# Block 2's 68 key and weight columns computed with the rows turned round, three of four rows ahead in the MLP's second products, and block 2's product parts, chunks and gates made at another place

**Profile.** The page is one execution under the profiler, slowest core; times in us unless marked ns, Lnnn a source line. Parts: engine busy times, 40 slices in busy tenths (PEclk is TensorE's granted clock), DMA queues, the critical chain, the costliest instruction groups (busy, mean ns, idle before and its releaser), DMA issues. The chain is left out here.

```text
span 3994.7 us, 48828 instructions
## 1 busy us (share of the span) xinstructions
PE 3677.9 (92%) x20616; PEld 2954.7 (74%) x20616; DVE 1655.1 (41%) x2996; ACT 1071.2 (27%) x1995; POOL 675.7 (17%) x580
## 2 busy tenths in 40 slices
PE   6999988879988998998999999999989998899999
PEld 3486555549876756666788888888877886687789
DVE  1002445855147858832433333334544435313431
ACT  3001223233143333233332111113333232141330
POOL 0000000002121101103521111113321112121352
PEclk8999989988888999999999999999999999999999
DMA  6111000021100111113421111111111111021242
GB/s 227 32 32 64 11 21 1 1 98 54 49 22 25 40 32 54 56 49 106 151 77 43 53 43 44 52 43 59 49 35 53 43 45 46 28 59 51 88 157 101
DMA packets 228891, 229.09 MB, mean 57 GB/s; under 512 B 11696, under 2 KB 185920, under 8 KB 228544
## 3 DMA queue, kind: packets, MB, share of 16 engines
q1 hardware_dynamic: 214848, 200.79, 16.3%
q10 hardware_dynamic: 13824, 25.17, 1.7%
HBM read 188.18 MB, written 37.75 MB: 57 GB/s over the span
## 5 line engine op out<-in xcount | busy, mean ns | idle before, releaser
L356 PE MATMUL pg<-t,t 128*128 128x256 f32 (+1 forms) x7896 | 1486.3, 343 | 60.8 <-ACT t L765 16.1
L356 PEld LDWEIGHTS pg<-t,t 128*128 128x128 f32 x7896 | 1192.5, 193 | 269.7 <-issue 77.9
L356 PE MATMUL pg<-t 128*128 128x256 f32 (+4 forms) x5506 | 1197.3, 372 | 63.4 <-POOL t L2971 18.8
L356 PEld LDWEIGHTS pg<-t 128*128 128x128 f32 (+2 forms) x5506 | 846.3, 193 | 273.9 <-issue 147.5
L522 POOL TENSOR_TENSOR t<-t,t 128x1024 fp32r<-128x1024 f32 x136 | 322.4, 2380 | 1171.7 <-ACT t L514 1171.7
L356 PEld LDWEIGHTS po<-t 128*128 128x128 f32 (+2 forms) x2694 | 365.2, 193 | 69.3 <-issue 31.2
L356 PE MATMUL po<-t 128*128 128x64 f32 (+5 forms) x2694 | 392.4, 296 | 9.1 <-DVE t L1337 8.9
L368 PE MATMUL pg<-t 128*128 128x128 f32 x1160 | 190.6, 298 | 143.0 <-DVE t L2330 22.7
L368 PEld LDWEIGHTS pg<-t 128*128 128x128 f32 x1160 | 146.5, 152 | 229.6 <-issue 103.9
L356 PE MATMUL po<-t,t 128*128 128x512 f32 (+2 forms) x1512 | 299.6, 349 | 2.2 <-DVE t L843 1.3
L356 PEld LDWEIGHTS po<-t,t 128*128 128x128 f32 (+1 forms) x1512 | 235.7, 190 | 44.3 <-issue 7.7
(11 more groups left out here) (384 smaller groups left out, 2693.3 us busy)
## 6 DMA issues: line engine op xcount, KB each, us to landing
t<-in_w_in_dram SPq DMA_DIRECT2D x100, 512.0 KB, 4.1
t<-in_w_ff_dram SPq DMA_DIRECT2D x32, 1024.0 KB, 5.3
gates_between<-t ACTq DMA_DIRECT2D x96, 256.0 KB, 2.0
t<-gates_between SPq DMA_DIRECT2D x96, 256.0 KB, 2.7
t<-in_w_in_dram SPq DMA_DIRECT2D x15, 1024.0 KB, 5.3
t<-in_w_ada_dram SPq DMA_DIRECT2D x12, 1024.0 KB, 6.1
t<-in_x_dram SPq DMA_DIRECT2D x16, 512.0 KB, 8.6
x_between<-t SPq DMA_DIRECT2D x16, 512.0 KB, 2.6
```

Of the source, the lines that this page charges most:

```text
L356: ins = T.e.matmul(out, a, b, start=start and i == 0, stop=stop and i == n - 1, skip_group_check=True)
```

**Timings so far.**

| what | value |
|---|---|
| time, median of 3 executions | 4020.43 us (3997.14 to 4022.35) |
| the profiled execution, its own time | 3995.97 us |
| its span in the profile | 3994.7 us |
| TensorE matmuls busy | 3677.9 us (92%), 20616 instructions |
| VectorE busy | 1655.1 us (41%) |
| ScalarE busy | 1071.2 us (27%) |
| GpSimd busy | 675.7 us (17%) |
| mean granted TensorE clock | 0.957 of full speed |

**Computes.**

```python
h = rms_norm(x, attn_norm_g)
(a_q, a_k, a_v, i_q, i_k, i_w, b_uv, c_q, c_k, c_v, gates) = split_cols(h @ w_in)
y_a = dsa_attention(a_q, a_k, a_v, i_q, layer_norm(i_k, ...), i_w)   # top-256 keys chosen by an index score
u, v = jnp.split(jax.nn.gelu(b_uv), 2, axis=-1)
y_b = chunked_sgu(u, v, ...)
y_c = diff_attention(c_q, c_k, c_v, lam, ...)
g = jax.nn.sigmoid(gates).reshape(bsz, seq, 3, D_MODEL)
merged = g[:, :, 0] * (y_a @ w_branch_a) + g[:, :, 1] * (y_b @ w_branch_b) + g[:, :, 2] * (y_c @ w_branch_c)
x = x + merged @ w_out
h2 = rms_norm(x, mlp_norm_g)
x = x + jnp.square(jax.nn.relu(h2 @ w_ff1)) @ w_ff2
x = rms_norm(x, final_norm_g)
```

**Modification.**

- The 68 key columns: the weights' 68 columns are now the stationary operand and 512 rows stream past them, so the result is 68 partitions by 512 columns, twice. ScalarE copies it to SBUF, and TensorE transposes it into tiles of 128 rows by 68. The first half's products are made two slices at a time beside the norm's last four rounds. The second half's transposes stand in the middle of the next section ("iq").
- MLP second products: the first three tiles' products over slices 0 to 2 are made ahead of the first wait for slice 3.
- Block 2's branch products: the high and low parts of the first two branches in order (y_b and y_c) are made between the two attentions, in the mixing, by ScalarE and GpSimd (before: after the mixing, and the second branch's low parts by VectorE). The ring of gate buffers has five in place of four, begins with those that are free early, each waits for its own last users, and chunks of weights are asked for after the third gate load.

```diff
@@ -711,15 +711,22 @@
     def gate(self, g):
         return self.gate_src(self.order[g // 8], g % 8)
 
-    def parts(self, y, low, high):
-
-        self.y, self.low, self.high = y, low, high
-
-    def sum(self, p, m, bufs):
-
-        self.m, self.bufs = m, bufs
+    def parts(self, y, low, high, ahead=1):
+        self.y, self.low, self.high, self.ahead = y, low, high, ahead
+    def rest_there(self, n, k):
+        return self.s_rest.at(n * self.kt + k + 1) if n < self.ahead else self.s_parts.at((n - self.ahead) * self.kt + k + 1)
+    def sum(self, p, m, bufs, more=()):
+        self.m, self.bufs = m, [b for b, _ in more] + bufs
+        self.free = [events for _, events in more] + [[self.t_out[48 - len(bufs) + q]] for q in range(len(bufs))]
         self.begin, self.first = p.ends(), len(p.chunks) - len(p.announced)
-        self.t_in = [p.expect(f"gate_in_{i % len(bufs)}") for i in range(48)]
+        self.t_in = [p.expect(f"gate_in_{i % len(self.bufs)}") for i in range(48)]
         self.s_gate, self.s_sum = p.sig("gate"), p.sig("branch_added")
         self.added, n = {}, 0
         for i, piece in enumerate(self.pieces):
@@ -782,10 +789,10 @@
             yield
 
 
-def pool_first_rest(B, G, rows):
-    br = B.order[0]
+def pool_first_rest(B, G, rows, n=0):
+    br = B.order[n]
     for k in rows:
-        G.wait_ge(*B.s_high.at(k + 1))
+        G.wait_ge(*B.s_high.at(n * B.kt + k + 1))
         G.e.tensor_tensor(B.low[br][k], B.y[br][k], B.high[br][k].bitcast(F32), ALU.subtract).then_inc(*G.give(B.s_rest))
     yield
 
@@ -795,7 +802,7 @@
         ch, br, h, c = B.pieces[i]
         n, hs, u = B.order.index(br), slice(h * 512, h * 512 + 512), B.U[i]
         for k in ks:
-            T.wait_ge(*(B.s_parts.at((n - 1) * B.kt + k + 1) if n else B.s_rest.at(k + 1)))
+            T.wait_ge(*B.rest_there(n, k))
             ins = three(T, u.x[:, :], (w.block(p.high, k, c), w.block(p.low, k, c)),
                         (B.high[br][k][:, hs], B.low[br][k][:, hs]), k == 0, k == B.kt - 1)
         return ins
@@ -834,7 +841,7 @@
             V.wait_ge(*B.s_mhigh.at(B.whole.index(i) + 1))
             v.tensor_tensor(B.of(B.mlow, i), B.of(B.m, i), B.of(B.mhigh, i).bitcast(F32), ALU.subtract
                             ).then_inc(*V.give(B.s_mparts))
-    for k in range(B.kt):
+    for k in range(B.kt if B.ahead == 1 else 0):
         left(1, k)
     for i, (ch, br, h, c) in enumerate(B.pieces):
         u, b = B.U[i], B.bufs[i % len(B.bufs)]
@@ -890,11 +897,11 @@
         SP.wait_ge(*B.t_out[j])
         if i >= n:
             SP.wait_ge(*(B.s_sum.at(B.added[i - n]) if i - n in B.added else B.U[i - n].free))
-        elif i < len(B.outs):
-            SP.wait_ge(*B.t_out[48 - len(B.outs) + i])
         else:
-            SP.all_of(B.begin)
+            SP.all_of(B.free[i])
         SP.e.dma_start(B.bufs[i % n], p.gd[j]).then_inc(B.t_in[i][0], 16)
+        if i == 2:
+            p.sp_chunks(B.first + 4)
         if i % per == per - 1:
             now = B.first + i // per
             upto = p.nloaded
@@ -1712,16 +1719,17 @@
     lane = p.lanes[0]
     ki = p.ki = Keys(p, s)
     pe_add_out(p, o, lane["T"], lambda t: N.round(t, pe_norm, p, lane["T"]))
-    N.finish(pe_norm, p, lane["T"], beside=lambda t: pe_keys(p, ki, N, t, lane["T"]))
-    for t in range(4, NT):
-        pe_keys(p, ki, N, t, lane["T"])
+    N.finish(pe_norm, p, lane["T"], beside=lambda i: pe_keys(p, ki, N, 0, range(2 * i, 2 * i + 2), lane["T"]))
+    pe_keys_turned(p, ki, 0, lane["T"])
+    pe_keys(p, ki, N, 1, range(KT), lane["T"])
     p.use_slots()
     for src, kt, cols in first2(p):
         p.announce(src, kt, cols)
     dve_add_out(p, o, lane["V"], lambda t: N.round(t, dve_norm, p, lane["V"]))
     N.finish(dve_norm, p, lane["V"])
     act_add_out(p, o, lane["A"], lambda t: N.round(t, act_norm, p, lane["A"]), lambda: act_keys(ki, lane["A"]))
-    N.finish(act_norm, p, lane["A"])
+    N.finish(act_norm, p, lane["A"], beside=lambda i: act_keys_out(ki, 0, lane["A"]) if i == 3 else None)
+    act_keys_out(ki, 1, lane["A"])
     act_splits(p, lane["A"])
     pool_keys(ki, lane["G"])
     for t in range(NT):
@@ -1739,19 +1747,39 @@
     def __init__(self, p, s):
         self.raw = p.rounded(s.t512b, [128, KT, 68], 0, F32)
         self.high, self.low = p.rounded(s.vc, [128, KT, 68]), p.rounded(s.kcT, [128, KT, 68])
-        self.u, self.full = p.s.next(), []
         self.there, self.s_high, self.s_low = p.expect("y0"), p.sig("key_weights_high"), p.sig("key_weights_rest")
-
-
-def pe_keys(p, ki, N, t, T):
+        self.rows, self.s_rows = s.t1024[0:68, 1, :], p.sig("key_rows")
+        self.u, self.tiles = p.s.next(), p.s.next()
+        self.half = []
+        self.full = []
+def pe_keys(p, ki, N, h, rows, T):
+    hs = slice(h * 512, h * 512 + 512)
     T.wait_ge(*ki.u.before)
     T.wait_ge(*ki.s_low.at(1))
-    T.wait_ge(*N.U[t, 1].free)
-    for k in range(KT):
-        ins = three(T, ki.u.x[:, t * 128:t * 128 + 68], [x[:, k, t, :] for x in p.h], (ki.high[:, k, :], ki.low[:, k, :]),
-                    k == 0, k == KT - 1)
-    ins.then_inc(*T.fill(ki.u, t == NT - 1))
-    ki.full.append(ki.u.full)
+    T.wait_ge(*N.U[4 * h + 3, 1].free)
+    for k in rows:
+        ins = three(T, split(ki.u.x[0:68, hs], 128), (ki.high[:, k, :], ki.low[:, k, :]),
+                    [x[:, k, 4 * h:4 * h + 4, :] for x in p.h], k == 0, k == KT - 1)
+    if k == KT - 1:
+        ins.then_inc(*T.fill(ki.u, h == 1))
+        ki.half.append(ki.u.full)
+def pe_keys_turned(p, ki, h, T):
+    T.wait_ge(*ki.tiles.before)
+    T.wait_ge(*(ki.u.free if h else ki.s_rows.at(1)))
+    for t in range(4 * h, 4 * h + 4):
+        ins = T.e.transpose(ki.tiles.x[:, t * 128:t * 128 + 68], ki.rows[:, t * 128:t * 128 + 128], p.ident[0:68, 0:68])
+    ins.then_inc(*T.fill(ki.tiles, h == 1))
+    ki.full.append(ki.tiles.full)
+def act_keys_out(ki, h, A):
+    hs = slice(h * 512, h * 512 + 512)
+    A.wait_ge(*ki.half[h])
+    A.e.activation(ki.rows[:, hs], ki.u.x[0:68, hs], ACT.Copy).then_inc(*(A.free(ki.u) if h else A.give(ki.s_rows)))
 
 
 def act_keys(ki, A):
@@ -1860,7 +1888,7 @@
                        lambda br, ch: s.wb[br][:, ch * 512:ch * 512 + 512], [b[:, :] for b in s.gs])
     B.parts(*([[y[:, k, :] for k in range(2)] for y in ys] for ys in (
         (s.aqT, s.ybT, s.cqT), [p.rounded(y, [128, 2, S]) for y in (s.aqT, s.ybT, s.cqT)],
-        [p.rounded(y, [128, 2, S]) for y in (s.iqT, P2, s.ckT)])))
+        [p.rounded(y, [128, 2, S]) for y in (s.iqT, P2, s.ckT)])), ahead=2)
     s.s_ws, s.s_lam = p.sig("sgu_weights_masked"), p.sig("lambda_exp")
     s.s_kroot, s.s_knormed = p.sig("key_roots"), p.sig("keys_normed")
     s.s_p, s.s_sq, s.s_out = p.sig("difference"), p.sig("root_of_squares"), p.sig("attention_out")
@@ -1878,7 +1906,8 @@
 def finish_branches2(p, s):
     B, one = s.B, p.lanes[0]
     p.g = Ring([*p.pg, p.po])
-    B.sum(p, p.xt, [b[:, :] for b in s.gs + s.rb])
+    B.sum(p, p.xt, [b[:, :] for b in s.gs], [(b[:, :], s.q.written[-2:]) for b in s.rb]
+          + [(s.wsT[:, :, :].rearrange("p a b -> p (a b)"), [s.U["sgu", NT - 1].full])])
     B.sum_split(p, p.rounded(p.xt, [128, KT, S]), p.rounded(s.cv, [128, KT, S]))
     s.t_x = [p.expect(f"x{t}") for t in range(NT)]
     pe_products(p, B, one["T"])
@@ -1944,7 +1973,11 @@
 def pe_mix2(p, s, T, Td, Tf):
     T.all_of(s.begin)
     th, win, flags = s.th, s.win, set()
-    run(pe_split_T(p, s, T, "iq", win[:, 768:1024], 256, th))
+    iq = pe_split_T(p, s, T, "iq", win[:, 768:1024], 256, th)
+    for k in range(KT):
+        next(iq)
+    pe_keys_turned(p, p.ki, 1, T)
+    run(iq)
     for g in range(2):
         u = s.U["kt", g] = p.g.next()
         T.wait_ge(*u.before)
@@ -1953,7 +1986,7 @@
     run(pe_split_T(p, s, T, "cq", win[:, 1604:1860], 256, th))
     run(pe_split_T(p, s, T, "ck", win[:, 1860:2116], 256, th))
     run(pe_split_N(p, s, T, "cv", win[:, 2116:2372], 256, th))
-    attention = chain(pe_diff2(p, s, Td), until(flags, "av"), pe_attend2(p, s, Td, flags))
+    attention = chain(pe_diff2(p, s, Td), until(flags, "av"), rest(4), pe_attend2(p, s, Td, flags))
     beside = chain(pe_filler2(p, s, Tf, flags), pe_gates(p, s.B, Tf, range(24), th))
     run(both(pe_index2(p, s, T, flags), both(attention, beside, R2), R1))
 
@@ -2128,12 +2161,12 @@
     V.own()
     v.tensor_scalar(lam[:, 0:1], lam[:, 0:1], -LAMBDA_INIT, None, ALU.add).then_inc(*V.step())
     for t in range(NT):
-        x = p.ki.u.x[:, t * 128:t * 128 + 68]
-        V.wait_ge(*p.ki.full[t])
+        x = p.ki.tiles.x[:, t * 128:t * 128 + 68]
+        V.wait_ge(*p.ki.full[t // 4])
         v.tensor_copy(s.kn[:, t, 0:64], x[:, 0:64]).then_inc(*V.step())
         copied = V.prev
         v.tensor_scalar(s.iw[:, t, :], x[:, 64:68], 0.5, None, ALU.mult).then_inc(
-            *(V.free(p.ki.u) if t == NT - 1 else V.step()))
+            *(V.free(p.ki.tiles) if t == NT - 1 else V.step()))
         V.wait_ge(*copied)
```

(51 more changed lines are left out.)

**Estimate beforehand.** The prediction took TensorE, busy for 92% of the span, to bound the kernel. Key section 18, MLP 17 and block 2's products less moved copies 13 sum to 48 us, from 4020 to 3972 us, range 3938 to 3998.

**Outcome.** Run time went down by 1.4%.

| | before | changed |
|---|---|---|
| median time, same comparison | 4009.15 us (3997.14 to 4022.35, 4 executions) | 3954.24 us (3950.24 to 3955.57, 4 executions) |
| ratio | | 0.9862, 95% interval 0.9835 to 0.9888 |
| span of the profiled execution | 3994.7 us | 3949.0 us |
| TensorE busy | 3677.9 us, 20616 matmuls | 3643.7 us, 20480 matmuls |
| mean granted clock | 0.957 | 0.962 |

The kernel is faster by 1.4%, 55 us by the medians and 45.7 us between the two profiled executions.

The account below looks back on a forecast made before the run.

Parts of the forecast that it names:

- Key section: 192 products of 68 columns (about 41 us) become 48 of 512 plus eight transposes: 27 us less work, 18 us taken as gain.
- What was to be given back: Part of the key section's 27 us: norm rounds lose filling, second half needs the last tile, next section's weights split late.
- the new gaps: In the key section, they may keep the granted clock low (average 0.54, mostly 1.2 GHz); the 18 us allows for it.
- MLP: Eight waits for the last activation parts sum to 18.8 us; nine products for each of three tiles run ahead: 17 us less.
- Block 2's products: Waits for GpSimd's parts and late gate buffers shrink, slow matmuls behind them too: 14 us gained, 13 after the moved copies.
- The 4.66 us wait: In block 2's products, TensorE's wait for GpSimd's parts goes, since they are made during mixing; part of the 14 us.
- The 6.05 us wait: In block 2's products, the wait for buffers behind late gates mostly goes; part of the 14 us.
- the fifth buffer: In block 2's products, a fifth gate buffer trims the rest of the 14.2 us of waits.
- The moved copies: Four copies moved among the mixing work lose 1 us, taken off the 14 us of block 2's products.
- The strongest way to end slower: Thinner key section and moved copies leave TensorE at 1.2 GHz, lengthen mixing waits: 4045 us; slower by over 1% given 0.03.

**Why the prediction was right, and where it was not.**

**The main cause of the measured outcome** is that three stretches on TensorE's own path became shorter, in the traces by about the same amount each. In the two traces the key section ended 19.1 us sooner, block 2's branch products took 77.6 us in place of 94.4, and output and MLP 837.8 in place of 854.8; the mixing and the rest gave 7.2 us back, and the spans differ by 45.7 us. Each was also put into the kernel before by itself, and its stage gained nearly the same there: 18.7, 15.4 and 18.0 us. The whole kernels gained less evenly. With only the MLP's products over three of four slices made ahead it took 3980.96 us against 4002.51, with the turned key section alone 3991.17 against 4006.25, with the product parts, ring and chunks alone 4000.82 against 4006.25, for there the mixing took 22 us more. The three ratios, 0.9946, 0.9958 and 0.9981, multiply to 0.9885, just inside the interval of the whole change (0.9862, 0.9835 to 0.9888).

**The total.** Forecast was 3972 us, 48 less than the 4020 at hand; measured were 3954.24 us, 55 less than the 4009.15 of the same comparison. The range 3938 to 3998 held it, and faster by over 1% was given 0.61. The gain of 48 us was 7 short of that between the medians and 2 more than that between the profiles (45.7). Of the 18 us between 3972 and 3954, 11 are the kernel before, whose three executions at hand had a median of 4020 and whose four have 4009. That the sum fits so well is in part luck: the products gained 3 us more than forecast and the moved copies cost 6 more, as told below, and the key section and a part of the mixing that the copies don't touch gave 3 us that were not forecast.

**Key section, forecast 18 us.** Measured 19.1 in the stage. What was to be given back was given back: TensorE stood 6.55 us before the section that follows (iq), until GpSimd had split its first weights. The clock had fallen to 0.50 by then, and the first 24 matmuls took 7.27 us, 303 ns each, where the 72 after them took 17.05, 237 ns each. But the reason for the gain was told too simply, as 192 matmuls of 215 ns against 48 of 258. The 215 ns held at half the clock. A pause of 2.83 us stands ahead of the section in both kernels, and the clock fell behind it in both. In the kernel before it then stood at 0.50 from 973 to 1020 us, while TensorE was busy without a pause; in the changed one it was back at 1.00 from 974 us. With the same 192 matmuls widened to 272 columns, three quarters of them useless, the clock was 1.00, a matmul took 129 ns, and the section ended 16.2 us sooner. So most of this section's gain could be had without any matmul less. The whole kernel with the widened matmuls took 4001.73 us against 4006.25, only 4.5 less, for its mixing ran slow for a stretch. The prediction feared that the new gaps would keep the clock low. It was 1.00 under the new products in spite of gaps of 1.44 us.

The Trainium skill, "TensorE: Matmul & The Clock Gate", section "What's actually happening", says that a gate sets the array's clock by how busy the engine has recently been, with 1.2 and 2.4 GHz as its two levels. The two levels agree with the traces (0.50 and 1.00 in the windows). If busy is read as the profile's busy time, the rest does not: the narrow matmuls filled 10.00 of 10.00 us and stayed at 0.50, the wide ones filled 10.00 of 10.00 and stayed at 1.00. The measurement decides here.

**MLP, forecast 17 us.** Measured 18.0 in the stage with the rows alone, 17.0 in the whole change. TensorE's wait for the last activation parts fell from 2.35 to 0.22 us in seven rounds, and a round from 92.2 to 90.1 us. Alone it was worth 21.5 us by the medians (ratio 0.9946, 0.9931 to 0.9961), and the interval holds 18. The step was right in its mechanism: work that needs nothing of the late operand was put in front of the wait for it, on the engine that sets the time. But it was not right for the eighth round. There TensorE stood 3.53 us for the low parts of weights from VectorE, more than the 2.35 that went, because the three products made ahead need three pieces of weights. The waits thus fell from 18.8 to 5.0 us, 13.8 and not 17. The rest of the 17.0 is mostly clock: before, two of seven rounds took 93.7 us in place of 92.2, and after it none was longer than 90.1.

**Block 2's products, forecast 14 us.** Measured 16.8 in the stage: mis-sized by 3 us, and wrong in one reason. The 4.66 us wait for GpSimd's parts went as said; with the parts put back to their old place the products took 86.5 us, so making them early is worth nearly 9 us in this stage. The 6.05 us wait was laid to buffers behind late gates. It was ScalarE: the split of a chunk of weights that was not there yet stood in front of the gates' sigmoids. In the trace of the kernel before, ScalarE stood 8.58 us for that chunk, and VectorE, which empties the accumulators, 8.14 us for ScalarE. The wait went because the change also asks for the chunk early, a part that the sum doesn't name; to that extent the term was met by luck. With only the early request for that chunk taken out, and all five gate buffers left in, ScalarE stood 6.94 us before that split, TensorE waited 3.90 us, and the products took 83.9 us, 6.3 more. What the fifth buffer gives was not run by itself; the other waits in the products fell from 8.7 to 6.5 us between the traces.

**The moved copies, forecast 1 us lost.** This term was too small: the copies that moved among the mixing work cost it 5 to 7 us. Counted from a wait of TensorE for VectorE that every trace has in the middle of the mixing (3.3 us long) to the end of the mixing, the three kernels with the copies there took 332.7 to 335.1 us, and the five without them 326.3 to 327.8. TensorE got two new waits for ScalarE, 5.7 and 5.2 us, which no kernel without the copies has. Over the whole mixing the loss doesn't show between the changed kernel and the one with only the copies put back (842.7 and 842.2 us), for ahead of the copies, in code that is the same, the second was 6.8 us slower at a lower clock. Between the kernel before and the changed one it does: 7.3 us lost behind that wait and 1.6 gained ahead of it make the 5.7 by which the mixing grew. So products and moved copies together gave 16.8 less some 7, about 10 us, where 13 were forecast. Moving the copies bought nearly 9 us in the products for 5 to 7 in the mixing, and whether that pays is not settled: the ratios to the kernel before with and without it are 0.9862 (0.9835 to 0.9888) and 0.9897 (0.9876 to 0.9917), and the intervals overlap.

**The strongest way to end slower** was that the thinner key section and the moved copies leave TensorE at 1.2 GHz into the next section and lengthen the waits of the mixing, for 4045 us. The waits did grow, by the 5 to 7 us above. The clock did not stay low: it was 1.00 from 1005 us on, 7 us into the next section. A slow stretch of some 17 us does exist, but not by the change: in three of eight profiles, one of them with the mixing's code untouched, the clock fell near 1400 us of the span behind a pause that did no harm in the others. The changed kernel's profile had none. What sets it was not found.

**What to carry to other kernels.**

Where TensorE reads 100% busy, look at the granted clock of that stretch: narrow matmuls ran at half the clock for 44 us here, and even useless columns made them faster. Before work is moved among other work because an engine has room there, ask who waits for that engine: the four copies, forecast at 1 us, cost 5 to 7. To see that, a stage had to be cut at an event ahead of the copies; over the whole stage the clock hid it. Before a wait of the bounding engine, put whatever does not need the late operand; before blaming buffers for a late eviction, look whether an engine that works in order stands at something else. A stage must be compared over several kernels or executions before a few microseconds of it are explained.

**What the runs showed of the hardware that was not expected.**

- Matmuls of 128 by 128 against 68 columns, with some transposes among them, ran at a granted clock of 0.50 from 973 to 1017 us without a pause, 215 ns each; against 272 columns at 1.00, 129 ns each. Under the 512-column matmuls of the next section, from 1017 us, the clock was 0.53 from 1020 to 1022 us and 1.00 from 1022 to 1025.
- The same pause of about 1.3 us before the same instructions left the clock at 1.00 in five kernels' profiles and was followed by a slow stretch in three (0.53 over 40 us in one), worth about 17 us.
- A pause of 4.66 us cost a further 1.9 us in the nine matmuls after it in one trace (4.18 us in place of 2.31), and 1.3 us in another (3.64).
- A VectorE instruction on 128 by 3 elements took 2.33 and 2.27 us, in place of 0.17, while GpSimd made low parts of 128 by 1024, and ended when these did. It was so in all three kernels with the copies in the mixing. The kernel before has one such, of 2.31 us, beside a split of weights by GpSimd.
